# Routing of a product-key mixer: the rank one-hots are made on GpSimd instead of VectorE

### What is the reference?

```python
def peer(z, w_query, sub_keys, expert_u, expert_v):
    T = z.shape[0]
    qry = (z @ w_query).reshape(T, P_HEADS, 2, P_DKEY // 2)
    sc = jnp.einsum('thcd,hcnd->thcn', qry, sub_keys).astype(jnp.float32)
    s_half, i_half = lax.top_k(sc, P_TOPK)
    cand_s = (s_half[:, :, 0, :, None] + s_half[:, :, 1, None, :]).reshape(T, P_HEADS, P_TOPK * P_TOPK)
    cand_i = (i_half[:, :, 0, :, None] * P_NKEYS + i_half[:, :, 1, None, :]).reshape(T, P_HEADS, P_TOPK * P_TOPK)
    top_s, top_pos = lax.top_k(cand_s, P_TOPK)
    ids = jnp.take_along_axis(cand_i, top_pos, axis=-1)
    gate = jax.nn.softmax(top_s, axis=-1)
    ...
```

### What does the change do?

GpSimd writes the one-hots itself: after decoding a head it issues sixteen `tensor_scalar` compares, one for each rank r, each of which writes every sixteenth element of the one-hot buffer; its product follows. VectorE's compare is gone; a wait for the decoded ranks stays where it stood in the next head. After the last unit VectorE no longer makes one-hots.

```diff
                                         ).then_inc(decoded, 1)
                 assert step.n == NDECODE, step.n
 
+                pool.wait_ge(decoded, h + 1)
+                if h:
+                    pool.wait_ge(looked_up, h)
+                carry()
+                for r in range(TOPK):
+                    last = nc.gpsimd.tensor_scalar(hot[:, 0:2 * nt, :, r], both_halves(ranks, h), float(r), None,
+                                                   ALU.is_equal)
+                last.then_inc(hots_ready, 1)
                 pool.wait_ge(hots_ready, h + 1)
                 nc.gpsimd.tensor_tensor(hot[:, 0:2 * nt, :, :], hot[:, 0:2 * nt, :, :],
...
-            def onehots(h):
-                nt = unit_tiles(h)
-                dve.wait_ge(decoded, h + 1)
-                if h:
-                    dve.wait_ge(looked_up, h)
-                nc.vector.tensor_tensor(
-                    hot[:, 0:2 * nt, :, :],
-                    both_halves(ranks, h).unsqueeze(3).to_broadcast([P, 2 * nt, TOPK, TOPK]),
-                    it_f[:, :].unsqueeze(1).unsqueeze(1).to_broadcast([P, 2 * nt, TOPK, TOPK]), ALU.is_equal
-                    ).then_inc(hots_ready, 1)
-
...
                     if c == 0 and not first:
-                        onehots(h - 1)
+                        dve.wait_ge(decoded, h)
                     dve.wait_ge(s_used[c], h + 1)
...
-            onehots(UNITS - 1)
             dve.wait_ge(exped, 1)
```

### What does the profiler show before the change?

One profiled execution on the slowest core, in us unless ns is written; L12 is line 12 of the kernel. 1 busy time (PEld: TensorE's weight loads), 2 busy tenths in 40 slices (PEclk: granted clock), 3 DMA queues, 4 the chain that ended last, 5 costly groups with the idle time before them and its releaser, 6 DMA issues. The chain is left out here.

```text
span 3669.8 us, 31870 instructions
## 1 busy us (share of the span) xinstructions
PE 3152.3 (86%) x10192; PEld 1838.4 (50%) x10192; DVE 2561.6 (70%) x5295; ACT 764.7 (21%) x1847; POOL 1241.1 (34%) x1041
## 2 busy tenths in 40 slices
PE   8898598689793998767998576999999999999995
PEld 4476444355362534422554374555555555555553
DVE  2213777787697668712767996888878877888886
ACT  1101212442221214400222163111111111111112
POOL 0000424244333232201433474444344434444432
PEclk9799799579896996677999798999999999999997
DMA  5134578679953495554996079999999999999997
GB/s 182 59 111 171 180 276 317 254 281 397 353 177 145 172 348 196 200 169 154 375 368 229 23 169 289 413 413 416 415 412 414 415 409 411 414 411 411 412 413 260
DMA packets 330633, 1067.34 MB, mean 291 GB/s; under 512 B 129378, under 2 KB 156642, under 8 KB 244066
## 3 DMA queue, kind: packets, MB, share of 16 engines
q0 software_dynamic: 95728, 687.91, 47.0%
q1 hardware_dynamic: 229330, 368.95, 28.3%
q10 hardware_dynamic: 5408, 8.46, 0.6%
HBM read 1015.95 MB, written 49.27 MB: 290 GB/s over the span
## 5 line engine op out<-in xcount | busy, mean ns | idle before, releaser
L263 POOL DMA_INDIRECT lk_rows<-in_expert_uv,lk_ids x640 | 966.6, 1510 | 1726.1 <-DVE lk_sums L304 1628.3
L273 DVE SCALAR_TENSOR_TENSOR lk_rows<-lk_rows,lk_z_rows 128x1024 f32<-128x1024 f32 x648 | 779.0, 1221 | 268.8 <-DMA lk_rows<-in_expert_uv,lk_ids 222.4
L304 DVE SCALAR_TENSOR_TENSOR lk_sums<-lk_rows,lk_weights,lk_sums 128x1024 f32<-128x1024 f32 x647 | 829.9, 1283 | 39.9 <-ACT lk_weights L286 2.0
L2225 PE MATMUL ps<-zT_C,ex_u 128*128 128x384 f32 x2048 | 675.1, 490 | 34.7 <-DVE ex_a L2264 25.1
L2238 PE MATMUL ps<-ex_a,ex_v 128*128 128x384 f32 x2048 | 672.3, 488 | 30.7 <-DVE ex_a L2264 15.0
L2225 PEld LDWEIGHTS ps<-zT_C,ex_u 128*128 128x128 f32 x2048 | 391.3, 192 | 313.2 <-issue 41.3
L2238 PEld LDWEIGHTS ps<-ex_a,ex_v 128*128 128x128 f32 x2048 | 388.4, 190 | 309.8 <-DVE accT L2273 24.2
L281 ACT ACTIVATE lk_weights<-lk_weights 128x2 f32<-128x2 f32 x324 | 65.9, 203 | 1657.1 <-DVE lk_rows L273 1656.7
L2273 DVE TENSOR_TENSOR accT<-accT,ps 128x384 f32<-128x384 f32 x248 | 127.3, 547 | 75.1 <-PE ps L2238 75.1
L286 ACT ACTIVATE lk_weights<-lk_weights,lk_gates 128x1 f32<-128x1 f32 x640 | 153.5, 287 | 10.5
L580 PE MATMUL ps<-w_ret_C,zT_C 128*128 128x512 f32 (+1 forms) x256 | 115.3, 608 | 8.5 <-PEq L1623 8.5
(11 more groups left out here) (584 smaller groups left out, 3816.9 us busy)
## 6 DMA issues: line engine op xcount, KB each, us to landing
ex_u<-in_expert_uT SPq DMA_DIRECT2D x128, 512.0 KB, 16.1
ex_v<-in_expert_v SPq DMA_DIRECT2D x128, 512.0 KB, 13.1
gate_scratch<-ga_stage SPq DMA_DIRECT2D x6, 4096.0 KB, 23.3
ex_gates<-gate_scratch SPq DMA_DIRECT2D x128, 192.0 KB, 9.8
w_merge_A<-in_w_merge SPq DMA_DIRECT2D x8, 1792.0 KB, 7.1
w_merge_B<-in_w_merge SPq DMA_DIRECT2D x8, 1792.0 KB, 11.1
w_merge_C<-in_w_merge SPq DMA_DIRECT2D x8, 1792.0 KB, 11.2
lk_rows<-in_expert_uv,lk_ids POOLq DMA_INDIRECT x640, 11.1
```

The costliest lines, as they stand in the source:

```text
L263: pool.indirect_dma_start(out=self.slot[:, s, :], out_offset=None, in_=self.a["expert_uv"], in_offset=bass.IndirectOffsetOnAxis(ap=index, ...
L273: self.nc.vector.scalar_tensor_tensor(out=u, in0=u, scalar=1.0, in1=self.z[:, t % 2, :], op0=ALU.mult, op1=ALU.mult, accum_out=self.w[:, t ...
L304: self.nc.vector.scalar_tensor_tensor(out=total, in0=v, scalar=w, in1=total, op0=ALU.mult, op1=ALU.add).then_inc(self.added, 1)
L2225: last = nc.tensor.matmul(ps[:, n % HB, 0:DENSE], U[:, n % UB, k, :], zD[:, k, :], start=(k == 0), stop=(k == KD - 1))
```

### How fast was the old version?

| what | value |
|---|---|
| median of three runs | 3666.59 us (3663.33 to 3675.81) |
| profiled execution, its time / its span | 3671.89 / 3669.8 us |
| busy over the span: TensorE, VectorE, ScalarE, GpSimd | 86%, 70%, 21%, 34% |
| stretch 340 to 460 us (routing of A in it): VectorE, GpSimd, TensorE busy | 91.53, 48.49, 80.92 us of 120 |
| stretch 1005 to 1165 us (B): the same | 142.10, 63.31, 110.67 us of 160 |
| stretch 1975 to 2120 us (C): the same | 130.15, 55.71, 91.50 us of 145 |

### What was predicted before the run?

GpSimd's chain of decode, compares and product was to replace VectorE as the bound in routing. Steps (+13 us in A, +3 each in B and C) and bare ends (+6.5, +7.5, +8) gave about +41 us: 3708 us, range 3672 to 3760.

### Did it help?

Slower: a run takes 1.0% more time than it did.

The median of the kernel with the change is 3709.65 us (3702.24 to 3712.09) against 3667.68 us for the kernel before (the three runs given earlier and a fourth): ratio 1.0103, with a 95% interval of 1.0080 to 1.0127. It is slower by about 1%. The profiled execution took 3708.18 us, against 3671.89 us before.

What follows compares the result with a forecast made beforehand.

Steps and rivals of the forecast that it cites:

- GpSimd takes over as the bound: Routing parts: GpSimd's chain per head becomes 13.5 us in A, 16.3 in B and C, above VectorE's 10.4 and 14.1.
- The price of a compare: GpSimd's sixteen compares per head: 0.48 us each in A, 0.58 in B and C; 7.7 and 9.3 us a head.
- Steps: Spacing of heads in routing: over seven steps A loses 13 us, B and C 3 us each.
- Bare ends: After each part's last head the compares lie uncovered: 6.5 us in A, 7.5 in B, some 8 in C.
- The sum: Whole kernel: longer steps and uncovered last heads together add about 41 us.
- The strongest way to the other side: Compares at the copy's 0.26 us: chain of 12.1 us hides in B and C, 3651 us; over 0.3% faster given 0.10.

### Why was the prediction right, and where only sizes were off?

The main cause: with the sixteen compares GpSimd's work for one head (decode, compares, product) takes longer than VectorE's, so it sets the distance between heads and lies bare after the last head of each part. In part A, the first two tiles, a head took 13.2 us after the change and 11.6 us before, with GpSimd busy without a pause; after the last heads of the three parts 3.7, 4.7 and 10.4 us were added. With VectorE making the one-hots again in all of part A and for the last heads of B and C, and the rest of the change kept, the kernel took 3676.93 us against 3673.31 us for the kernel before, so these two places hold nearly all of the loss of 42 us.

- **GpSimd takes over as the bound.** Right. The chain was forecast at 13.5 us in A and 16.3 us in B and C; steps of 13.2 and 16.4 us were measured. A one-hot buffer with the rank outermost, so that each compare writes its numbers in a row, shortened GpSimd's chain in A by 1.0 us and the step by 1.0 us. (The whole kernel then took 3722.45 us against 3673.98, because in B and C VectorE's sum and an addition became longer.)
- **The price of a compare.** It was worked out from the slope of smaller compares, 0.47 us for 96 numbers, with a little added for the scattered write and the gap, 0.58 us in all. Measured: 0.530 us and 0.56 with the gap (for 64 numbers 0.45, where 0.48 was forecast). With the numbers written in a row it was 0.447 us, so the write's scatter is real and small.
- **Steps.** Forecast +13 us in A and +3 in B and in C; measured +11.5, +1.3 and +1.1. In B and C the step before was taken as 15.8 us, the mean spacing of the one-hots, of which the last comes sooner after its head than the others; between GpSimd's first copies of a head it was 16.2.
- **Bare ends.** Forecast +6.5, +7.5 and +8 us; measured +3.7, +4.7 and +10.4. In A and B the forecast counted the whole of the compares, and GpSimd's last product did end later, by 6.2 and 7.3 us counted from the last head's first copy. But before the change the last sums waited for the softmax, not for the product, which had been over for 2.5 us in A and 2.7 us in B when the sum began; that much was free. In C two units queue, the last head and the sample rows, and each has its sixteen compares: the 32-number ones of the sample rows still take 6.0 us. With only the one-hots of the last heads back on VectorE the time from the last head to the next stage was 12.3, 14.4 and 23.0 us, as before the change to 0.2 us, and the kernel took 3690.22 us against 3673.98 (ratio 1.0038, where the change had 1.0103).
- **The sum.** The terms came to 41 us; the same places in the traces differ by 32.7 us. The medians differ by 42 us, so the nearness of the forecast time to 3709.65 us is in part luck: 3.6 us of the difference of the profiled executions lie outside these places, in stretches that differ by -3.2 to +3.3 us and were not traced to a cause, and the interval of the ratio spans 29 to 47 us.
- **The strongest way to the other side**, compares as cheap as a copy (262 ns) and so a time of 3651 us, did not come true: even without the scattered write a compare took 447 ns. It left out a second obstacle. It let VectorE fall to about 14 us a head as soon as GpSimd's chain was short enough; with eight of the sixteen compares back on VectorE the chain was short enough, GpSimd idled, and the kernel still took 3684.86 us against 3673.98, since a cast on VectorE stood still until GpSimd's product was over (1.99 us instead of 0.18). With twelve of the sixteen back the product was over as the cast began, which took 0.18 us again; heads of A took 11.4 us, and the kernel 3671.39 us against 3673.31.

In B and C this standstill was there in the changed kernel as well (a shift of 0.19 us took 1.81 us), and VectorE's busy time fell by 11.2 us where 38.2 us had been taken off. By the timeline it cost next to nothing there: GpSimd, which sets the step, idled only 0.22 us between its product and the next decode, and VectorE would otherwise have waited for the product a moment later. No run takes the standstill away and leaves the rest. A reader who sees a busy VectorE in those heads and calls it the bound is misled by it.

The Trainium skill, "GPSIMD Engine Reference", section Key points, says that GpSimd shares its memory interfaces with VectorE and that VectorE's operations in a two-port mode or with two operands in SBUF contend for them. The traces agree on the two operands: an addition of two operands beside a product took 3.07 us instead of 0.33, while VectorE's searches for maxima beside such products kept their 0.23 us. The casts and shifts that stood still read one operand, and no trace here shows in which mode they ran.

### What carries over to other kernels?

Before moving work to an idle engine, add up that engine's whole chain for one turn and compare it with the turn of the engine that is to be relieved; then look at the last turn, where nothing covers the chain, and ask what else ended it before. A count of instructions matters beside their data: sixteen small compares took 8.9 us where VectorE's one operation took 1.74. By the two sizes measured (423 ns at 64 numbers, 530 at 96) some 0.21 us of each compare does not depend on its size, by estimate 3.3 of the 8.9 us. And where two engines hold each other up, the moment at which their long operations fall can weigh more than the work: with twelve of the sixteen ranks on VectorE a head of part A took 11.4 us, with eight of them 12.9 us.

### What was not expected of the hardware?

- A short operation on VectorE can stand still for as long as a product on GpSimd lasts. In the runs of this case casts and shifts of 0.17 to 0.19 us that began more than 0.1 us before a product's end took 0.35 to 2.30 us, additions of two operands 3.07 instead of 0.33 us, and each ended 0.03 to 0.19 us after the product. VectorE's searches for maxima were not held. Beside GpSimd's compares with a constant such a cast took 0.34 us at most. The standstill is counted as busy time, so it hides in an engine's share.
- It goes the other way too: with eight ranks on each engine, the compares in A that ran beside VectorE's one-hots (0.67 us, two operands) took up to 949 ns and 635 in the mean, the others 422.
- Writing every sixteenth number costs GpSimd's compare 83 ns at 96 numbers and 55 ns at 64; reading across costs VectorE's sum of 1,536 numbers 1.03 us (2.78 against 1.75).
